# Last group of a Mamba-2 scan: gate products in front of the scan, output blocks and y pieces loaded in other places

### What is the reference?

```python
def mamba_mixer(u, ...):
    proj = u @ in_w
    z = proj[..., :D_INNER]                       # the gate: 4 groups of 512 columns
    xbc = proj[..., D_INNER:D_INNER + CONV_DIM]
    ...
    y, h = ssd(xh, dt, A, B, C, ssm_state, 128)   # the scan, chunks of 128 tokens
    y = y + xh * d_skip[:, None]
    y = y.reshape(b, L, D_INNER) * silu(z)
    yg = y.reshape(b, L, SSM_GROUPS, D_INNER // SSM_GROUPS)
    yg = yg * rsqrt(mean(yg * yg, -1) + EPS)
    return (yg.reshape(b, L, D_INNER) * norm_w) @ out_w, new_conv, h

# trunk, layer 0
h = h + mamba_mixer(rms_norm(h, norm_w), ...)     # then the per-layer embedding, then attention
```

### What was edited?

For the last group, `fill` is empty and `lead` holds all six gate products. Output block 0 is still loaded at unit 0; blocks 1, 2 and 3 are loaded at units 1, 3 and 5, in place of units 6, 7 and 7. Piece 0 is loaded at unit 0 into the room of `rb`, pieces 1 and 2 at units 1 and 7 into the second half of a slot of `uH`/`uL`; pieces 3 and on go to `yin` as before. Piece 0 is split one unit's step earlier. Block 3 is split after piece 2, not before it.

```diff
-        yin0 = placed("yin0", SLOTS[2], [P, 2, KT, P])
+        yin0 = placed("yin0", SLOTS[2] + SLOT, [P, 2, KT, P])
...
             if last:
-                return {2: [("z", g, 2)], 4: [("z", g, 3)], 5: [("z", g, 4)], 6: [("z", g, 5)]}.get(u, [])
+                return []
...
-            return columns + [("z", g, 0), ("z", g, 1), ("x", g)]
+            return columns + [("z", g, t) for t in range(2 if g < NG - 1 else NY)] + [("x", g)]
...
         def landing(n):
-            return yin0 if n < 2 else yin
+            return rb[:, 0:KT * P].rearrange("p (k r) -> p k r", k=KT) if n == 0 else yin0[:, n % 2, :, :] if n < 3 else yin[:, n % 2, :, :]
...
         def load_piece(sp, n):
             t, x = PIECES[n]
-            if n >= 2:
+            if n > 2:
                 sp.wait_ge(q["piece_done"], n - 1)
...
         def rest_sync(sp, load_block):
...
-                load_piece(sp, n)
+                if n > 2:
+                    load_piece(sp, n)
...
         def rest_scalar(act):
...
-                if n == 1:
+                if n == 2:
+                    act.wait_ge(q["piece_low"], 3)
                     block_high(act, 3)
...
         def rest_vector(dve, chain):
...
-                if n == 1:
+                if n == 2:
                     block_low(dve, 3)
...
# the DMA queue's program, in the units of the last group's scan
                         load_block(0)
+                        stored_y(sp, 2 * NY - 1)
+                        load_piece(sp, 0)
+                    if g == NG - 1 and u == 1:
+                        sp.wait_ge(q["item_full"], len(ITEMS))
+                        load_piece(sp, 1)
+                        load_block(1)
+                    if g == NG - 1 and u == 3:
+                        load_block(2)
+                    if g == NG - 1 and u == 5:
+                        load_block(3)
                     if g == NG - 1 and u == 7:
-                        load_block(2)
-                        sp.wait_ge(q["piece_low"], 2)
-                        load_block(3)
+                        sp.wait_ge(q["piece_high"], 1)
+                        stored_y(sp, NY * (NG - 1))
+                        load_piece(sp, 2)
                     if u > SPARSE + 1:
                         store_y(g * NY + tile_of(u) - 2)
-                    if g == NG - 1 and u == NY:
-                        sp.wait_ge(q["item_full"], len(ITEMS))
-                        first_pieces(sp)
-                        load_block(1)
...
# ScalarE, in the units: piece_high(act, 0) at u == 6 moves in front of decay(n + 2)
# VectorE, in the units: piece_low(dve, 0) at u == 6 moves to right behind spread(n + 2)
```

More of the change, by code:

```diff
@@ L578, in piece_high @@
             need(act, q["piece_done"], n - 1)
-            act.copy(yh[:, n % 2, :, 0:YR[t]], landing(n)[:, n % 2, :, 0:YR[t]]).then_inc(q["piece_high"], 1)
+            act.copy(yh[:, n % 2, :, 0:YR[t]], landing(n)[:, :, 0:YR[t]]).then_inc(q["piece_high"], 1)
         def piece_low(dve, n):
@@ L583, in piece_low @@
             dve.wait_ge(q["piece_high"], n + 1)
-            dve.tensor_tensor(yl[:, n % 2, :, 0:YR[t]], landing(n)[:, n % 2, :, 0:YR[t]], yh[:, n % 2, :, 0:YR[t]].bitcast(F32), ALU.subtract).then_inc(q["piece_low"], 1)
+            dve.tensor_tensor(yl[:, n % 2, :, 0:YR[t]], landing(n)[:, :, 0:YR[t]], yh[:, n % 2, :, 0:YR[t]].bitcast(F32), ALU.subtract).then_inc(q["piece_low"], 1)
         def load_piece(sp, n):
             t, x = PIECES[n]
-            if n >= 2:
+            if n > 2:
                 sp.wait_ge(q["piece_done"], n - 1)
-            sp.dma_start(landing(n)[:, n % 2, :, 0:YR[t]], s["yT"][t][:, 8 * x:8 * x + 8, 0:YR[t]]).then_inc(piece_landed[n % 2], 16)
+            sp.dma_start(landing(n)[:, :, 0:YR[t]], s["yT"][t][:, 8 * x:8 * x + 8, 0:YR[t]]).then_inc(piece_landed[n % 2], 16)
         def stored_y(sp, m):
@@ L598, in load_row @@
             sp.dma_start(h[0:YR[t], t, :], a["xr"][t, 0:YR[t], :]).then_inc(row_landed[t], 16)
[L600 to L604, removed]
         def first_row(sp):
@@ L1735, in _ @@
                         take_unit(n + 2)
+                        if g == NG - 1 and u == 6:
+                            piece_high(act, 0)
                         decay(n + 2)
@@ L1738, in _ @@
                         block_high(act, 0, [u - 2])
-                    if g == NG - 1 and u == 6:
-                        piece_high(act, 0)
                     if g == NG - 1 and u == 7:
@@ L1980, in _ @@
                             spread(n + 2)
+                        if u == 6:
+                            piece_low(dve, 0)
                     else:
@@ L1994, in _ @@
                         block_low(dve, 0, [u - 2])
-                    if g == NG - 1 and u == 6:
-                        piece_low(dve, 0)
                     if g == NG - 1 and u == 7:
```

### Where does the old version spend its time?

One profiled execution on the slowest core, in us unless ns is written; L12 is line 12 of the kernel. 1 busy time (PEld: TensorE's weight loads), 2 busy tenths in 40 slices (PEclk: granted clock), 3 DMA queues, 4 the chain that ended last, 5 costly groups with the idle time before them and its releaser, 6 DMA issues.

```text
span 1181.3 us, 16055 instructions; the slowest of 8 cores (1159.6 to 1181.3 us)
## 1 busy us (share of the span) xinstructions
PE 1135.2 (96%) x6090; PEld 914.6 (77%) x6090; DVE 693.5 (59%) x1148; ACT 580.1 (49%) x1202; POOL 176.0 (15%) x176
## 2 busy tenths in 40 slices
PE   6999999999999999998998899999999999999988
PEld 6889778997789877997676688886677666669754
DVE  6487357973579636786377421243454579977523
ACT  6254576436744368354674311133244458775422
POOL 0100233002320023201243000000002124210000
PEclk8999999999999999999787788999999999999999
DMA  7213121611316022150529312153313355463220
GB/s 225 77 54 66 43 73 38 164 53 50 80 36 170 36 51 78 36 152 1 138 49 274 87 56 87 54 173 123 104 76 110 129 175 192 151 220 107 67 75 19
DMA packets 63631, 116.68 MB, mean 99 GB/s; under 512 B 25562, under 2 KB 47522, under 8 KB 59458
## 3 DMA queue, kind: packets, MB, share of 16 engines
q1 hardware_dynamic: 63554, 115.65, 32.9%
HBM read 102.27 MB, written 13.36 MB: 98 GB/s over the span
## 4 chain that ended last, share of the span: by engine, by line
PE 84%; DVE 8%; issue 4%; ACT 2%; DMA 1%; POOL 1%; SPq 0%; DVEq 0%; ACTq 0%; POOLq 0%
PE bank L567 12%; PE bank L568 12%; PE bank L569 12%; PE bank L2093 5%; PE bank L2095 5%; PE bank L2094 5%; PE bank L2159 4%; PE bank L2118 4%; PE bank L2116 4%; PE bank L2117 4%; PE bank L2169 3%; PE bank L2155 2%; DVE xbc L1851 2%; PE bank L864 2%; PE bank L976 2%
## 5 line engine op out<-in xcount | busy, mean ns | idle before, releaser
L2093 PE MATMUL bank<-uH,wxh 128*128 128x344 f32 x536 | 176.9, 330 | 8.3 <-DVE wxl L1758 7.4
L2095 PE MATMUL bank<-uH,wxl 128*128 128x344 f32 x536 | 171.8, 321 | 0.0
L2094 PE MATMUL bank<-uL,wxh 128*128 128x344 f32 x536 | 171.8, 320 | 0.0
L2093 PEld LDWEIGHTS bank<-uH,wxh 128*128 128x128 f32 x536 | 101.4, 189 | 12.1 <-issue 10.1
L2094 PEld LDWEIGHTS bank<-uL,wxh 128*128 128x128 f32 x536 | 101.3, 189 | 1.4 <-issue 1.4
L2095 PEld LDWEIGHTS bank<-uH,wxl 128*128 128x128 f32 x536 | 101.3, 189 | 0.0
L1851 DVE SCALAR_TENSOR_TENSOR xbc<-raw,cw,xbc 128x1035 f32<-128x1035 f32 x72 | 93.5, 1298 | 2.5
L567 PE MATMUL bank<-wh,yh 128*128 128x512 f32 (+1 forms) x192 | 82.2, 428 | 6.8 <-DVE yl L584 3.1
L558 DVE SCALAR_TENSOR_TENSOR wl<-wr,gk,wh 128x512 fp32r<-128x512 f32 x120 | 81.1, 746 | 9.7 <-ACT wh L547 9.4
L567 PE MATMUL bank<-wh,uqH 128*40 128x512 f32 (+1 forms) x200 | 80.5, 403 | 1.2 <-DVE uqL L515 1.2
L568 PE MATMUL bank<-wl,yh 128*128 128x512 f32 (+1 forms) x192 | 81.1, 423 | 0.0
(11 more groups left out here) (309 smaller groups left out, 2432.7 us busy)
## 6 DMA issues: line engine op xcount, KB each, us to landing
wr<-in_wblk SPq DMA_DIRECT2D x21, 2048.0 KB, 10.3
wx<-in_win SPq DMA_DIRECT2D x24, 512.0 KB, 4.4
mix<-scratch_acum SPq DMA_DIRECT2D x20, 512.0 KB, 4.1
wz<-in_wz SPq DMA_DIRECT2D x4, 2048.0 KB, 11.0
scratch_yT<-yT SPq DMA_DIRECT2D x20, 256.0 KB, 4.5
yin<-scratch_yT SPq DMA_DIRECT2D x10, 512.0 KB, 4.3
h<-in_xr SPq DMA_DIRECT2D x5, 512.0 KB, 6.0
scratch_h<-h SPq DMA_DIRECT2D x5, 512.0 KB
```

The lines of the kernel that those rows point to most:

```text
L2093: pe.matmul(to, wxh[:, n % 3, k, :], high, start=(k == 0), stop=False)
L2094: pe.matmul(to, wxh[:, n % 3, k, :], low, start=False, stop=False)
L2095: last = pe.matmul(to, wxl[:, n % 3, k, :], high, start=False, stop=(k == KT - 1))
```

### How long did it take before?

| | us |
|---|---|
| median of 3 runs | 1186.09 |
| lowest, highest | 1181.3, 1303.55 |
| the profiled execution, its time | 1183.13 |
| its span, slowest core (core 2) | 1181.3 |
| spans of the other cores | 1159.6 to 1180.4 |
| granted clock, core 2; cores 4 to 7 | 0.959; 0.981 to 0.987 |
| TensorE busy in the span | 1135.2 (96%) |
| VectorE, ScalarE, GpSimd busy | 693.5, 580.1, 176.0 |

### What happened to the run time?

Run time went up by 1.1%.

| | before | after |
|---|---|---|
| median, us | 1181.46 (9 runs) | 1192.46 (9 runs) |
| ratio, with 95% interval | | 1.011, 1.0074 to 1.0147 |
| the profiled execution, its time | 1183.13 | 1192.46 |
| its slowest core, span | 1181.3 (core 2) | 1190.7 (core 2) |
| its eight cores, in order | 1159.6 to 1166.6, then 1180.4 and 1181.3 | 1178.3 to 1190.7 |

A forecast was written before the change was run, and what follows sets the result against it. TensorE was taken to bound the kernel in the last scan. Scan ending 24 - 8 - 10 = about 6 us late, less 6 us of removed waits, gave 0: 1185 us, range 1173 to 1197, within 2% at 0.90.

The forecast's parts named there:

- start 24 us later: Four gate products moved in front of the last scan, 5.9 us each, delay its start by about 24 us.
- TensorE bounds the kernel here.: In two stretches of the last scan TensorE is busy 20.00 and 19.11 of 20 us, VectorE only 13.58 and 12.99.
- The dense units shrink by 8 us of the 19 that leave them.: Last scan, fourth to eighth unit: 41.8 us can shrink by 8, with 33 to 34 us as the least.
- The front part gives 10 us, since the first block lands sooner.: Front of the last scan: gives up one product's 5.9 us and perhaps 4 more as the first output block lands sooner.
- The 6 us of waits at the first output products go.: In front of the output products, most of TensorE's two 3.1 us waits, 6.2 us, should go through earlier splits and loads.
- The lower clock as an unknown.: Granted clock of 0.81 in this stretch, the largest unknown: products in front of it may run at full clock; no size given.
- The strongest way to the slower side: The scan shrinks only by its front part's 10 us, as its unit-to-unit chain sets it: +14 - 4, near 1196 us.

### Why was the prediction wrong?

The change made the kernel 1.1% slower (ratio 1.011, 1.0074 to 1.0147; 1181.46 to 1192.46 us), where 1185 us and no change were forecast. There are two causes and one gain, on a middle core 16, 12 and 5 us. The two causes overlap by about 2 us, as late loads have a small share in the first figure too: that core lost 21.7 us in all.

**The main cause: three gate products left a place where they were free.** The change moves four of TensorE's gate products out of the last scan and in front of it. With only the products moved and all loads in their old places, the kernel took 1188.36 us (ratio 1.0093), and a core in the middle of the eight 1179.0. With three of the four put back into the dense units of the scan (the later ones, from the fifth on, which work on full tiles) it took 1176.84, against 1174.71 for the kernel before beside it (0.9997), and the middle core 1162.7. The 16.3 us between the middle cores are three times the 5.5 us of a product. In those units the state is updated every ten microseconds with the products and without (29.2 and 30.0 us for three units), as VectorE is busy for 26 of every 30 us in both cases.

**The second cause: block loads of 2 MB in front of small loads that the scan needs.** Each unit of the scan needs a load of 512 KB with its decays, which ScalarE works on first. In the changed kernel the decay load of unit 4 landed 14 us after its issue and the next after 16, where 4.4 is the median. ScalarE waited for them (12.7 us), VectorE behind it, and TensorE behind both (21.7 us in all, once 12.6; 10.5 are left with the loads out of the way). With blocks 0 and 1 and two pieces queued ahead of the scan's decay loads, the changed kernel took 1179.99 us instead of 1192.46.

**The gain:** earlier blocks and pieces shorten the out projection from 136.4 to 131.7 us.

In the terms of the prediction's sum: the scan was to start 24 us later, win back 10 in its front part and 8 in its dense units, and 6 at the output products, together nothing. By the medians over the cores it started 19.6 us later (a product takes 5.5 us at full clock, not 5.9), the front part won back 1.4, the dense units up to the eighth lost 7.4 (36.7 to 44.1 us), and the out projection won 4.3. This adds up to 21.3 us, as much as the spans of these cores grew (1163.5 to 1184.9).

Point by point:

- *"TensorE bounds the kernel here."* This is the step that failed first. It was read from core 2, the slowest, where TensorE was busy for 20.00 and 19.11 of 20 us and VectorE for two thirds. That core's granted clock was 0.81, between TensorE's levels of 1.2 and 2.4 GHz, so TensorE's work took longer there. The two windows also end at 620 us, where the dense units go on to 631. From the fourth to the eighth unit, core 2 and then core 5, a core at full clock:

```profile
589.00:631.00 42.00, 37.59 (x174) 29.02 (x173) 31.32 (x44) 31.58 (x59) 17.57 (x13) 0.81 0.35 75
```

```profile
590.00:627.00 37.00, 31.82 (x170) 24.58 (x170) 33.35 (x44) 31.58 (x59) 15.18 (x13) 0.98 0.40 118
```

  VectorE was busy for 31.32 us on core 2, not the 28 of the prediction, and on core 5 for 33.35 of 37, more than TensorE. All rows of the prediction are from core 2.
- *The dense units shrink by 8 us of the 19 that leave them.* From the fourth to the eighth unit the slowest core took 41.8 us before and 41.1 after. The term of 8 us measured 0.8. (The 19 should be 17.7, three products of 5.9 us.) With the loads out of the way the stretch was still 38 us, 4 us less, and 36 when block 0 was split before the scan as well. The 33 to 34 us that were taken as VectorE's least are near its busy time on core 5. But its waits for other engines come on top, and the cores at full clock already needed only 36.7 us, so there was little to win on them: with the products gone and the loads out of the way they took 38.
- *The front part gives 10 us, since the first block lands sooner.* It measured 0.9 on the slowest core (26.25 to 25.38 us from unit 0 to unit 3). The block did not land sooner: the queue works in program order, and the load stood behind a decay load that waits for the scan's first unit. It was issued at 588.99 us, 1.5 us before the first unit's update, just as in the kernel before (561.20 and 562.73). TensorE had worked on gate products for 33 us by then, with a DMA share of 0.00 from 560 to 580 us. With the load moved ahead of that wait, the part shrank from 25.5 to 18.2 us on the median core, a gain of 7 where 10 was forecast. With one product moved and no load it was 18.9, so nearly all of this is TensorE's product and hardly any the block: the place of the load was misread.
- *The 6 us of waits at the first output products go.* They did; the out projection is 4.7 us shorter by the early loads.
- *The lower clock as an unknown.* It worked in two ways. On cores 2 and 3 of the kernel before it lasted until 735 us (granted clock 0.81, but for short stretches) and made the slowest core 17 us slower than the middle one. In the changed kernel every core had 1.00 from 665 to 790 us. The out projection of the slowest core, which took 148.1 us at the lower level, now takes 131.6. This is why the time grew by 11 us only, where a middle core lost 21. The prediction names the clock as open and puts no such gain into its sum, so it is luck that the measured time came as near to the forecast as it did. In the changed kernel, on the other hand, TensorE's idle time was followed by 17 us at 0.50, its lower level. Matmuls added to hold the clock raised it from 0.74 to 1.00 from 600 to 620 us, and TensorE's other work in the scan took about 8 us less, but the kernel got 5.4 us slower for 17.7 us of added work. What the half clock cost the kernel is open. In the dense units it is at most 4 of the 11 us of the two products there, as VectorE's own 26 of 30 us leave no more.
- *The strongest way to the slower side* was a scan that shrinks only by its front part because a chain from unit to unit sets it, at 1196 us. The mechanism was right for the dense units, but it was given no weight in the sum. The front part hardly shrank, though, and the late loads are not in it.

The Trainium skill's page "TensorE: Matmul & The Clock Gate" says, in Part 1, that the array's clock is gated to half when the engine has been idle, and that activity releases it; the trace agrees (0.50 from the wait of 12.6 us on, 1.00 with the added matmuls from 600 to 620 us). The page "DMA: Bandwidth & Descriptors" says, under "Queues, rings and completion order", that each DMA engine takes the descriptors of a ring in their order; by that a small load behind a block on one queue starts late, and the 14 and 16 us of the two decay loads agree.

What is left: with the loads out of the way and block 0 split before the scan, the changed kernel came to 1174.09 and 1176.91 us, still with the three products in front. The same loads with the products back in the dense units were not tried; blocks 1 to 3 go into rooms that the products read.

### What carries over to other kernels?

Work that fills gaps of the busiest engine is free as long as another engine sets the pace around it; before moving it, find the interval between two updates of the carried state and ask which engine is busy through it, on a core at full clock and not on the slowest alone. When a stage gets faster, the lead time of every load in it shrinks, so a large load must not be queued in front of a small one that the next step needs: put it ahead of the first wait that belongs to the stage. A load comes early only if nothing in its queue's program waits ahead of it.

### What did the runs show of the hardware?

- In the kernel before, two cores of one die (2 and 3) were granted 0.81 from about 573 to 735 us, with a short stretch at 0.50 on core 2 (665 to 671 us), while the other two of the die kept 1.00 through most of it. Core 2, core 0 of the same die, and core 5 of the other, all in the out projection:

```profile
671.00:734.00 63.00, 63.00 (x250) 51.82 (x249) 10.90 (x16) 8.05 (x12) 1.08 (x2) 0.81 0.15 50
```

```profile
671.00:734.00 63.00, 63.00 (x292) 52.20 (x291) 12.12 (x17) 10.15 (x15) 1.08 (x2) 1.00 0.22 76
```

```profile
662.00:776.00 114.00, 114.00 (x522) 93.59 (x521) 28.68 (x43) 23.50 (x36) 2.70 (x5) 1.00 0.24 81
```

  The Trainium skill's page "TensorE: Matmul & The Clock Gate" (Part 1, "Seeing it yourself") names a limit of 13/16 of the clock for a whole die when several of its cores run dense matmuls. The level agrees; here it held a pair of cores and not the die. Why the changed kernel was not held at it is not settled by these runs. Pauses in the scan need not be the reason: the kernel with one product moved has a full scan, and in none of its seven executions that count for the ratio was a core's mean clock below 0.976, where held cores of the kernel before show 0.956 to 0.967.
- A 512 KB load issued behind a 2 MB load and a piece landed after 14 to 16 us, with DMA shares of 0.83 (602 to 609 us) and 1.01 (609 to 626 us), against a median of 4.4 us.
